# Products of a zero block issued on TensorE inside six long waits of a four-layer transformer and state-space kernel

**Profiler page.** How to read it: one execution, slowest core, us unless ns; L and a number is a source line. 1 busy time by engine, 2 the same in 40 slices (tenths; PEclk the granted TensorE clock), 3 DMA queues, 4 the chain that set the end, 5 groups by cost and what they waited for, 6 DMA issues and landing times.

```text
span 2233.8 us, 28207 instructions
## 1 busy us (share of the span) xinstructions
PE 2111.8 (95%) x10423; PEld 1768.4 (79%) x10423; DVE 1452.9 (65%) x1532; ACT 1212.1 (54%) x1507; POOL 41.6 (2%) x76
## 2 busy tenths in 40 slices
PE   7999995869999999999899987999999899989999
PEld 7888874658888888888788776888788799878887
DVE  5655456558898889889555565545554579575544
ACT  4444466447777777777444574544444466554443
POOL 1000001000000000000000010000000000000000
PEclk9999997979999999999999998999999999989999
DMA  7545433238898889889555441555455435414551
GB/s 274 188 175 184 171 129 113 76 126 345 327 357 332 341 327 354 332 342 354 186 187 188 170 172 57 186 188 187 171 188 188 154 133 191 149 39 170 188 188 57
DMA packets 64663, 457.03 MB, mean 205 GB/s; under 512 B 7410, under 2 KB 7903, under 8 KB 10175
## 3 DMA queue, kind: packets, MB, share of 16 engines
q1 hardware_dynamic: 63760, 455.24, 55.2%
q0 software_dynamic: 384, 0.46, 0.3%
q10 hardware_dynamic: 430, 0.15, 0.0%
HBM read 454.77 MB, written 1.05 MB: 204 GB/s over the span
## 4 chain that ended last, share of the span: by engine, by line
issue 79%; PE 16%; DVE 2%; POOL 1%; DVEq 1%; ACT 1%; POOLq 0%; ACTq 0%
PE gu L1616 2%; PE gu L1614 2%; PE gu L1615 2%; PE acc L1614 2%; PE acc L1615 2%; PE acc L1616 2%; PE acc L1681 1%; PE acc L1683 1%; PE acc L1682 1%; POOL qk_rstd L562 1%; DVE wlo L980 0%; DVEq L1395 0%; POOL n_rstd L487 0%; DVE aux L1424 0%; DVE big L1396 0%
## 5 line engine op out<-in xcount | busy, mean ns | idle before, releaser
L980 DVE TENSOR_TENSOR wlo<-raw,whi 128x2048 fp32r<-128x2048 f32 x437 | 1000.5, 2291 | 459.9 <-ACT whi L572 458.4
L572 ACT ACTIVATE whi<-raw 128x2048 fp32r<-128x2048 f32 x437 | 836.0, 1914 | 265.3 <-PE acc L1616 213.1
L1614 PE MATMUL gu<-whi,actA_hi 128*128 128x512 f32 x1472 | 586.8, 399 | 5.2 <-DVE actA_lo L1185 3.4
L1616 PE MATMUL gu<-whi,actA_lo 128*128 128x512 f32 x1472 | 575.6, 391 | 0.0
L1615 PE MATMUL gu<-wlo,actA_hi 128*128 128x512 f32 x1472 | 574.3, 390 | 0.0
L1614 PEld LDWEIGHTS gu<-whi,actA_hi 128*128 128x128 f32 x1472 | 277.6, 189 | 59.8 <-DVE actA_lo L1185 3.6
L1616 PEld LDWEIGHTS gu<-whi,actA_lo 128*128 128x128 f32 x1472 | 277.2, 188 | 59.1
L1615 PEld LDWEIGHTS gu<-wlo,actA_hi 128*128 128x128 f32 x1472 | 278.1, 189 | 53.6
L1614 PE MATMUL acc<-whi,hT_hi 128*128 128x512 f32 x656 | 257.5, 392 | 2.1 <-DVE hT_lo L1216 2.1
L1616 PE MATMUL acc<-whi,hT_lo 128*128 128x512 f32 x656 | 256.7, 391 | 0.0
L1615 PE MATMUL acc<-wlo,hT_hi 128*128 128x512 f32 x656 | 256.4, 391 | 0.0
(11 more groups left out here) (317 smaller groups left out, 2180.7 us busy)
## 6 DMA issues: line engine op xcount, KB each, us to landing
raw<-in_slabs SPq DMA_DIRECT2D x425, 1024.0 KB, 4.8
raw<-in_slabs SPq DMA_DIRECT2D x4, 704.0 KB, 3.9
raw<-in_slabs SPq DMA_DIRECT2D x3, 768.0 KB, 4.1
raw<-in_slabs SPq DMA_DIRECT2D x4, 512.0 KB, 3.6
x<-in_x SPq DMA_DIRECT2D x2, 512.0 KB, 3.8
out<-x SPq DMA_DIRECT2D x2, 512.0 KB, 2.8
raw<-in_slabs SPq DMA_DIRECT2D x1, 128.0 KB, 2.2
aux<-in_mla_q_norm POOLq DMA_DIRECT2D x1, 96.0 KB, 7.0
```

What stands on the lines that cost most here:

```text
L572: act.activation(whi[:, n0 % SPLIT], raw[:, n0 % RAW], ACT.Copy).then_inc(slab_hi, 1)
L980: dve.tensor_tensor(wlo[:, n0 % SPLIT], raw[:, n0 % RAW], whi[:, n0 % SPLIT].bitcast(F32), ALU.subtract).then_inc(slab_split, 1)
L1614: pe.matmul(o, xh, wh, start=start, stop=False)
L1616: return pe.matmul(o, xl, wh, start=False, stop=stop)
```

**Old kernel.**

- median of 3 runs: 2238.27 us (2235.48 to 2238.74)
- profiled execution, its own time and span: 2235.53 us, 2233.8 us
- busy share of the span: TensorE, VectorE, ScalarE, GpSimd: 95%, 65%, 54%, 2%
- mean granted clock of TensorE: 0.974 of full speed
- mean DMA rate: 205 GB/s

**Computes.**

```python
def first_block(x):                       # DEPTH = 2
    x = x + short_conv_mixer(rmsnorm(x))  # layer 0
    x = x + swiglu(rmsnorm(x))            # 2816 wide
    x = x + mla_mixer(rmsnorm(x))         # layer 1: latent attention, 8 heads
    x = x + moe_swiglu(rmsnorm(x))        # 8 experts, top 2, 2048 wide
    return x

def second_block(x):                      # two layers, each ffn, mixer, ffn
    x = x + 0.5 * swiglu_2(rms_norm(x))
    x = x + moba_mixer(rms_norm(x))       # layer 0: attention, 8 heads of 128
    x = x + 0.5 * swiglu_2(rms_norm(x))
    x = x + 0.5 * swiglu_2(rms_norm(x))
    x = x + mamba2_mixer(rms_norm(x))     # layer 1: state space, chunks of 128
    x = x + 0.5 * swiglu_2(rms_norm(x))
    return x
```

**Change tried.** A helper, `idle_products`, issues a given number of products of the zero block (128 by 128) with itself, repeated to 512 columns, into a bank that nothing reads at that moment. It is called ahead of eight semaphore waits in six places. The zero block is cleared by VectorE as its first instruction, with a semaphore of its own, and no longer by GpSimd.

```diff
@@ semaphores
+        zero_ready = sem("zero_ready")
@@ GpSimd
-            pool.memset(zero_r[:, :].bitcast(F32), 0.0)
             pool.memset(mask[:, :], 0.0)
@@ VectorE
+            dve.memset(zero_r[:, :].bitcast(F32), 0.0).then_inc(zero_ready, 1)
@@ TensorE
+            def idle_products(bank, n):
+
+                for _ in range(n):
+                    pe.matmul(bank.rearrange("p (a n) -> p a n", a=4), zero_r[:, :],
+                              zero_r[:, :].unsqueeze(1).broadcast_to([P, 4, P]), start=True, stop=True)
@@ norm_T
                     if not f.deferred:
+                        if b == 0 and f.m:
+                            idle_products(gu[:, 0], 24)
                         pe.wait_ge(norm_tok, 2 * (f.dm + 1))
@@ attention
+                if f.n == 1:
+                    pe.wait_ge(mla_evac, 6)
+                    idle_products(acc[:, 2], 64)
+                else:
+                    pe.wait_ge(qkv_evac, 5)
+                    idle_products(acc[:, 0], 36)
                 pe.wait_ge(q["qk_done"], 4)
@@ router
                 r.then_inc(router_tokens, 1)
 
+                idle_products(gu[:, 0], 22)
                 pe.wait_ge(route_const, 1)
                 pe.wait_ge(route_sel, 1)
@@ routed
+                idle_products(gu[:, 0], 22)
                 pe.wait_ge(rows_lo_done, 1)
                 gather(0, 0)
+                idle_products(gu[:, 0], 12)
                 each_expert(pe, at)
@@ start of TensorE's program
             pe.sem_inc(slab_used, SPLIT)
+            pe.wait_ge(zero_ready, 1)
+            idle_products(gu[:, 0], 26)
             pe.wait_ge(masks_ready, 2)
             pe.wait_ge(rows_loaded, 16 * len(row_loads))
             for t in range(3):
                 r = pe.transpose(gu[:, 1, t * P:(t + 1) * P], vec_rows[:, t, :], ident[:, :])
             r.then_inc(vecs_full, 1)
+            idle_products(gu[:, 0], 10)
             pe.wait_ge(vecs_ready, 1)
```

**Effect.** Change in run time: -0.29%.

The changed kernel takes 2233.49 us (median; 2225.57 to 2240.22) against 2238.76 us before (2235.39 to 2251.62). The ratio is 0.9971, with a 95% interval of 0.9960 to 0.9981: 6.5 us less by the ratio, about half of the 12.8 us that were forecast. Its executions spread over 15 us. The profiled one took 2234.65 us, so its trace is that of a middling execution; that of before is from a quick one (2235.53 us). Between these two the spans differ by only 0.9 us, so gains and losses by stretch nearly cancel there.

A forecast was written before the change was run, and what follows sets the result against it. After long waits on other engines, TensorE was taken to set the pace at clock 0.50. Gains by stretch summed to 15.6 us, less 3 us of caution: 2225.5 us forecast, range 2219 to 2232.

The forecast's parts named there:

- The waits stay and the slow work behind them gets shorter: At the changed places, other engines' waits stay; zero products keep TensorE's clock high, shrinking slow stretches by 15.6 us in sum.
- MoBA attention gains 1.0 us, as its heads soon wait for ScalarE: MoBA attention: a high clock after the wait saves only 1.0 us, because its heads soon wait for ScalarE.
- The start gains 2.6 us: Kernel start: 3.3 us gained, less 0.7 for ten products (2.3 us) in a 1.57 us wait, giving 2.6 us.
- MLA attention gains 2.8 us: MLA attention after its 19.76 us wait: 0.9 + 0.9 us from transposes and 1.0 from scores, 2.8 us.
- a general caution: 3 us taken off the summed gains, for other engines' gaps in these stretches and 5 us idle in the MLA wait.
- Routing gains 5.6 us: Routing and first experts: gather products 3.0 us, first eight expert products 1.7, cumulative sums 0.9; together 5.6 us.
- The strongest way to the other side: At all filled waits, products run at 0.43 us each and overrun by 1.3 to 7.5 us: about 2268 us; slower 0.04.

**Why the prediction was right in direction and wrong in size.**

The forecast was 2225.5 us, 12.8 us less than before; measured were 2233.49 us, a ratio of 0.9971 (0.9960 to 0.9981), 6.5 us less. **The main cause of the shortfall: two of the groups of products did not do what they were put there for.** The 64 products ahead of MLA attention ended 3.7 us before the wait did, the clock fell behind them, and the head-by-head work then stayed at the low clock for some 20 us; the stretch came out 7.4 us longer than forecast. The 22 products ahead of the first gather stood behind a branch, could not start before the rows were ready, and pushed the gather back by 7.4 us; routing came out 5.9 us longer than forecast. With 78 products in place of the 64 the kernel took 2222.97 us (0.9921), with the 22 moved ahead of the branch 2228.50 us (0.9943), with both 2218.91 us (0.9901).

Step by step:

- *The waits stay and the slow work behind them gets shorter.* Right, wherever the products came within 0.8 us of the end of the wait. Behind the state-space norm the clock was 1.00 in place of 0.50, and the stretch was 2.8 us shorter in all six traces with the change or a variant of it (forecast 3.6: the first group of transposes gave 0.4 us in place of 0.9, as the wait for VectorE behind it grew from 0.98 to 1.41 us, and the second gave 0.4 us as well).
- *MoBA attention gains 1.0 us, as its heads soon wait for ScalarE.* 3.4 us in three of the six traces, 0.7 to 1.1 us in the others. The 36 products leave 1.5 us of the wait idle; in the three traces with 3.4 us the clock held through it, in the other three it fell within 2 us after it. Of the 3.4 us, 2.1 come from the scores and 1.3 from the products of probabilities and values behind them, which the forecast left out: they ran at 0.50 for 10.2 us before and for 3.4 us in these three. In the trace of the changed kernel this unforecast gain hid 2.4 us of the shortfall, which is luck.
- *The start gains 2.6 us.* It gained 1.6 to 2.0 us in four traces and nothing in two. The 26 products ahead of the vector transposes fit. The ten behind them take 2.5 us, and 3.9 us in the two traces without a gain, where 2.5 us were left idle behind the 26 and the clock fell. The wait that they stand in was 1.57 us, so the first norm's transposes begin 0.6 to 2.7 us later than before; what the full pace gives the work behind them has to pay for that first.
- *MLA attention gains 2.8 us, less a part of a general caution for the 5 us left idle.* **This step failed.** The idle rest was seen, put at 5 us, and priced as a part of the 3 us taken off in all. It cost the whole gain and more: attention was 4.6 us longer than before in the trace, and 2.9 and 10.7 us longer in two other traces with the same 64 products. Over many executions they show no gain: without them the ratio was 0.9965 (0.9948 to 0.9982). With 78 products in their place attention was 3.7 us shorter than before, and 2.6 us in another trace, which is about the forecast.
- *Routing gains 5.6 us.* **This step failed too.** The wait of 5.8 us ahead of the gather was taken from the chain of waits as VectorE's. It was the branch's: products that depend on nothing started 6.3 us after the cumulative sums, with the releaser "issue". The trace of before had the hint, as VectorE was itself idle for 4.5 us after the cast of the token count, and no engine had ended that idle time; TensorE's compare-and-branch lasts 3.58 us there, to 460.46 us. Routing came out 0.3 us longer; with the same products ahead of the branch it was 5.0 us shorter.
- *The strongest way to the other side, all products at the low clock and overrunning every wait.* It did not come: 64 products took 14.7 us, 24 took 5.6 us. An overrun of 7.4 us did come, in one place and for another reason.

Why the clock stays low for so long once it has fallen in attention is shown only in part. TensorE was busy for 5.00 of 5 us at 0.50, with groups of eight 128-column transposes and eight small score products; one execution went on like that for some 30 us, and the kernel without the 64 products left it after 12 us. The same work keeps a clock of 1.00 that it starts with. Transposes are not needed for it: with the 22 products taken out of the routed stage, the gather, 32 products of 128 columns without a transpose among them, ran at 0.50 for 6.8 us, with TensorE busy throughout (stretch; its length, busy us and instructions of TensorE, its weight loads, VectorE, ScalarE and GpSimd; clock, DMA share, GB/s):

```profile
475.00:480.00 5.00, 5.00 (x25) 5.00 (x25) 0.00 (x0) 0.00 (x0) 0.00 (x0) 0.50 0.00 0
```

What transposes alone would do is not shown. The Trainium skill, "TensorE: Matmul & The Clock Gate", Part 1, says that the decision on the clock runs free of the kernel, so that the same kernel differs from run to run. The traces agree: with the same 64 products, and the same instructions up to there, attention was 2.9, 4.6 and 10.7 us longer than before. The spread of the times fits too: the changed kernel took 2225.57 us at a mean granted clock of 0.989 and 2240.22 us at 0.982, and with 78 products in place of the 64 six executions lay within 4.5 us. The kernel without the 64 products still spread over 14 us, so it is not the 64 products that spread the times, but, as far as these runs show, an attention that begins behind an unfilled wait.

What makes the branch take so long is shown in part. From VectorE's cast to its first instruction behind the branch pass 4.0 to 4.5 us in all seven traces. In that of before, loading the count into a register takes 0.55 us, a register operation 0.22 us and the branch 0.07 us; then VectorE stands for 3.4 us, and TensorE's branch lasts 3.58 us. Three transfers of the instruction queues, of 16 KB and twice 8 KB, start in that stretch. So loading the code behind the branch is the likely cause, but no run here separates it. "Advanced Engine Details and Errata" in the Trainium skill, Control Flow Timing, puts a compare-and-branch at about 108 ns; the traces have 74 ns on VectorE but 3.6 to 4.2 us on TensorE, and the measurement decides.

**What to carry to other kernels.**

Filler products must reach the end of the wait: rests of 2.5 and 3.7 us cost all that 64 products should have given, and 14 more products gave 11 us. Before filling a wait, look at whether the engine can issue anything in it: where a branch on data stands ahead, and the engine named as the releaser is itself idle with "issue", filler goes ahead of the branch, not behind it. A wide spread of a kernel's times can be a sign that some stretch runs now at one clock level and now at the other: here the longer executions had the lower mean granted clock.

**What the runs showed of the hardware.**

- Products of a zero block raise the clock and hold it: at the start their spacing went from 0.43 to 0.23 us after 8 to 14 of them, and 78 of them kept 1.00 through a wait of 18 us.
- Idle rests of TensorE behind zero products: the clock held through 0.6 us ahead of MLA attention, through 0.8 us ahead of the state-space norm and through 1.0 to 1.8 us at the start in four traces; after 1.5 us ahead of MoBA attention it held in three traces and fell in three; after 2.5 to 3.7 us it fell in all five cases.
- The clock level can be sticky in either direction under the same instructions: MLA attention ran at 1.00 throughout when it began with a rest of 0.6 us or none, and, with a longer rest or an empty wait ahead, it ran at 0.50 for about 7, 12, 17, 20 and 31 us in five other executions.
- A branch on a value from memory cost VectorE and TensorE about 4 to 5 us each after the value was written, and zero products behind it, which depend on no data, did not start earlier.
